# Two decoder layers with a mixture of experts: TensorE's code of the wide items moved behind the layer loop

## The edit

The two-way branch on the kind at the head of an item becomes an explicit one. The code of the small items follows it directly, ends in a branch to the common end, and the common end and the item loop's own branch follow. The code of the wide items is written behind the end of the layer loop, is entered by the branch from the item's head, and ends in a branch back to the common end. The program leaves the layer loop by a branch over it. The products, their waits and the other engines' code are as before.

```diff
                     pe.wait_ge(xg_ready, turn)
-                    with pe.If(kind < NARROW_KINDS):
+                    item_head = nc.cur_bb
+                    pe.br_lt(kind, NARROW_KINDS, on_true="small_item", on_false="wide_item")
+                    with nc.body("small_item", valid_engines=(mybir.EngineType.PE,)):
                         with pe.If(odd < 1):
                             with pe.If(kind > TINY_KINDS - 1):
                                 narrow_matrix(0, 0, EVEN, even_full)
...
                             narrow_item(downs, g, turn)
                         with pe.Else():
                             tiny_item(downs, g, turn)
-                    with pe.Else():
-                        with pe.If(odd < 1):
-                            wide_matrix(0, 0, EVEN, even_full)
-                            wide_matrix(1, 2, UP, even_full)
-                        with pe.Else():
-                            wide_matrix(0, 0, ODD, odd_full)
-                            wide_matrix(1, 2, ODD_UP, odd_up_full)
-                        wide_item(downs, g, turn)
+                        pe.br("item_end")
+                    nc.switch_bb("item_end", parent=item_head)
                     pe.wait_ge(placeT_ready, g + 1)
                     gather(range(4, KB))
                     pe.wait_ge(plan_ready, l + 2)
...
                         scatter_halves()
                     with pe.Else():
                         scatter_whole()
+            last = nc.cur_bb
+            pe.br("all_done")
+            with nc.body("wide_item", parent=item_head, valid_engines=(mybir.EngineType.PE,)):
+                with pe.If(odd < 1):
+                    wide_matrix(0, 0, EVEN, even_full)
+                    wide_matrix(1, 2, UP, even_full)
+                with pe.Else():
+                    wide_matrix(0, 0, ODD, odd_full)
+                    wide_matrix(1, 2, ODD_UP, odd_up_full)
+                wide_item(downs, g, turn)
+                pe.br("item_end")
+            nc.switch_bb("all_done", parent=last)
```

## What the kernel has to compute

```python
D_MODEL, SEQ, DEPTH, N_EXPERTS, BLOCK = 1024, 256, 2, 16, 128   # all float32

for l in range(DEPTH):
    y = hybrid_mixer(h, w_in[l], b_forget[l], g_dil[l], g_fox[l], w_out[l])   # attention
    h = layer_norm(DEEPNORM_ALPHA * h + y, ln1_g[l], ln1_b[l])
    y = grouped_moe(h, w_router, b_router, w_gate[l], w_up[l], w_down[l])
    h = layer_norm(DEEPNORM_ALPHA * h + y, ln2_g[l], ln2_b[l])

# grouped_moe: top group of 4 experts, then the top 2 experts inside it for each token;
# tokens are gathered by expert, and for each block of an expert's tokens:
def expert_block(args):
    xblk, e = args
    a = jax.nn.silu(xblk @ w_gate[e]) * (xblk @ w_up[e])    # w_gate[e], w_up[e]: 1024 x 1024
    return a @ w_down[e]                                    # w_down[e]: 1024 x 1024
# the results, times their gates, are added back to the tokens' rows
```

## Where the time went without the edit

| what | before |
|---|---|
| time, median of 3 runs | 1264.8 us (1263.79 to 1269.25) |
| the profiled execution's own time | 1266.32 us |
| its span | 1264.7 us |
| TensorE (PE) busy | 1080.1 us, 85% |
| share of DMA in the chain that ended last | 37% |
| share of PE in that chain | 58% |
| "issue" in that chain | 2% |
| packets of the two instruction queues | 24 (0.39 MB) and 14 (0.11 MB) |
| mean granted TensorE clock | 0.931 |

### Its profile

The page is one execution under the profiler, slowest core; times in us unless marked ns, Lnnn a source line. Parts: engine busy times, 40 slices in busy tenths (PEclk is TensorE's granted clock), DMA queues, the critical chain, the costliest instruction groups (busy, mean ns, idle before and its releaser), DMA issues.

```text
span 1264.7 us, 17818 instructions
## 1 busy us (share of the span) xinstructions
PE 1080.1 (85%) x6272; PEld 561.6 (44%) x6273; DVE 349.0 (28%) x848; ACT 186.1 (15%) x376; POOL 4.6 (0%) x13
## 2 busy tenths in 40 slices
PE   7999978999976779668899999999999877666695
PEld 4776544444432334233467655444444333232342
DVE  1664641111111111111375555212012111111113
ACT  3233310000010000001223321101010000100000
POOL 0000000000000000000000000000000000000000
PEclk9999988999998879889899998999999988888888
DMA  9914399999999999999961436459999999999995
GB/s 375 406 67 189 123 407 415 418 425 428 428 427 429 425 430 428 428 389 425 419 275 56 154 131 259 195 211 420 426 409 429 429 426 429 427 429 428 429 405 216
DMA packets 37030, 444.61 MB, mean 352 GB/s; under 512 B 4352, under 2 KB 4608, under 8 KB 6144
## 3 DMA queue, kind: packets, MB, share of 16 engines
q1 hardware_dynamic: 35840, 439.91, 83.3%
q0 software_dynamic: 1152, 4.19, 0.8%
HBM read 443.04 MB, written 1.05 MB: 351 GB/s over the span
## 4 chain that ended last, share of the span: by engine, by line
PE 58%; DMA 37%; issue 2%; DVE 2%; ACT 0%; DVEq 0%; SPq 0%
DMA ring<-in_w_down_dram 37%; PE lo L619 12%; PE lo L631 10%; PE acc L530 9%; PE acc L508 5%; PE lo L606 5%; PE lo L731 3%; PE acc L594 3%; PE acc L692 2%; PE lo L594 1%; PE acc L492 1%; PE acc L572 1%; PE lo L560 1%; PE lo L549 1%; PE lo L547 1%
## 5 line engine op out<-in xcount | busy, mean ns | idle before, releaser
L631 PE MATMUL lo<-ring,work 128*32 128x512 f32 x2096 | 262.3, 642 | 135.6 <-DMA ring<-in_w_down_dram 125.2
L631 PEld LDWEIGHTS lo<-ring,work 128*32 128x32 f32 x2096 | 85.7, 115 | 289.9 <-DMA ring<-in_w_down_dram 140.6
L619 PE MATMUL lo<-ring,work 128*64 128x512 f32 x800 | 177.4, 599 | 7.6 <-DMA ring<-in_w_down_dram 4.2
L606 PEld LDWEIGHTS lo<-work,h 128*128 128x128 f32 x1152 | 144.2, 200 | 77.5 <-issue 73.8
L606 PE MATMUL lo<-work,h 128*128 128x128 f32 x1152 | 162.7, 292 | 10.6 <-issue 8.7
L530 PE MATMUL acc<-ring 128*128 128x256 f32 x512 | 116.5, 381 | 0.0
L619 PEld LDWEIGHTS lo<-ring,work 128*64 128x64 f32 x800 | 57.0, 138 | 122.4 <-issue 116.4
L530 PEld LDWEIGHTS acc<-ring 128*128 128x128 f32 x512 | 95.7, 190 | 18.8 <-issue 6.4
L1099 ACT ACTIVATE work<-lo 64x512 f32<-64x512 f32 x24 | 14.2, 593 | 484.8 <-PE lo L631 484.8
L1466 DVE COPY work<-lo 128x512 f32<-128x512 f32 x24 | 16.6, 692 | 225.4 <-PE lo L631 225.4
L692 PE MATMUL acc<-work 64*128 64x512 f32 x264 | 66.4, 621 | 0.9
(11 more groups left out here) (205 smaller groups left out, 704.2 us busy)
## 6 DMA issues: line engine op xcount, KB each, us to landing
ring<-in_w_gate_dram SPq DMA_DIRECT2D x64, 2048.0 KB, 18.8
ring<-in_w_up_dram SPq DMA_DIRECT2D x64, 2048.0 KB, 25.4
ring<-in_w_down_dram SPq DMA_DIRECT2D x48, 2048.0 KB, 24.6
ring<-in_w_in_dram SPq DMA_DIRECT2D x24, 1024.0 KB, 26.4
work<-in_w_down_dram SPq DMA_DIRECT2D x16, 1024.0 KB, 26.6
ln_gb<-in_w_down_dram SPq DMA_DIRECT2D x16, 1024.0 KB, 28.5
ring<-in_w_out_dram SPq DMA_DIRECT2D x8, 1024.0 KB, 28.7
ln_gb<-in_ln_dram POOLq DMA_DIRECT2D x8, 512.0 KB, 11.3
```

The costliest lines, as they stand in the source:

```text
L606: mm = nc.tensor.matmul(lo[:, 2 + k // 4, (k % 4) * P:(k % 4 + 1) * P], h[:, t, k * P:(k + 1) * P], place_t[:, t], start=(k % 4 == 0 and t ...
L619: mm = nc.tensor.matmul(lo[half * W:(half + 1) * W, bank, :], lhsT, slot[:, at:at + 512], start=start, stop=stop, skip_group_check=True)
L631: return nc.tensor.matmul(lo[at * T:(at + 1) * T, bank, :], lhsT, slot[:, col:col + 512], start=start, stop=stop, skip_group_check=True)
```

## Expected

Expert-weight transfers were taken to bound the kernel where the change acts, except at the start of layer 1's experts (TensorE). 1264.8 - 0.5 (saving) + 0.5 (cold entry) gave about 1264.8 us, range 1260 to 1270 us.

## Timing with the edit

Run time stayed within half a per cent, up by 0.39%.

The changed kernel takes 1270.87 us (median of 13 runs, 1268.84 to 1272.05) against 1264.8 us before; the ratio is 1.0039, with a 95% interval of 1.0025 to 1.0053, and the medians differ by 6.1 us. The profiled span went from 1264.7 to 1270.4 us.

A forecast was written before the change was run, and what follows sets the result against it.

The forecast's parts named there:

- The saving in layer 0: Layer 0's first item, between down product and gather: 3.54 us of idle may go, worth 0 to 1 us at the end.
- The price of a cold entry: Wide item's entry: fetching its code costs TensorE 3.5 to 5 us, at even odds that it is cold at all.
- So the loss is absorbed: Behind the wide item: TensorE's 17.55 us wait at 951.41 us absorbs the loss unless DMA runs dry; 0 to 2 us.
- The other side: Wide item: both far branches cold (5.21 + 3.54 us), DMA dry behind it, 1273 us; slower by over 0.5%: 0.14.
- The way back into the common end: Branch back from the wide item's code: the 3.5 to 5 us loss of a cold entry perhaps again.

## Afterwards

### Why the prediction was wrong

The forecast was no change, 1264.8 us with 1260 to 1270 us as the range; the kernel took 1270.87 us, 6.1 us more (ratio 1.0039, 1.0025 to 1.0053).

**The main cause.** The one wide item of this input enters code that TensorE does not have at hand. The wait for it made the item free its slots late, so that the transfers of the expert weights ran dry behind it (3 GB/s between 931 and 937 us). TensorE idled 5.40 us before the wide item's first product, where it had idled not at all, and ran the item's gate and up products in 30.04 instead of 27.68 us, as the granted clock was down at 0.50 (1.2 GHz) behind the pause: 7.76 us. The profiled execution came to the item 2.50 us early, so 5.26 us were left behind it, and 5.7 us stand at the end of the span. That it is a fetch shows in the instruction queue, which moved 4 packets between 880 and 960 us where the kernel before moved none. With a prefetch hint for the wide code ahead of the item loop the idle was 0, and the kernel took 1267.08 us. With the same far branches but the wide code inside the item loop it was 0 too; that kernel took 1271.42 us, as it paused 3.41 us in layer 1's first items instead. In the Trainium skill, "Runtime: NRT & Kernel Launch", section "Instruction fetch mechanics", it is stated that a taken branch whose target is not in the window of code held forces a fetch of the target before execution goes on, and that code comes in blocks of 16 KiB. The trace agrees with both: the pause and the packets stand at the entry, and 24 packets carry 0.39 MB, some 16 KB each.

**The saving in layer 0: not contradicted, not measured.** The prediction had the 3.54 us of idle behind the first item's down product vanish, in a stretch where DMA never rests, and gave them 0 to 1 us. They vanished, and DMA went from 423 to 428 GB/s between 183 and 351 us. What they were worth at the end no run shows. The changed kernel came to the wide item 2.50 us early (883.04 against 885.54), but an execution of the old code with 4.01 us of idle at that place in layer 0 came there at 882.88 us.

**The price of a cold entry: a little under-sized, its chance too low, one term missing.** It was put at 3.5 to 5 us, at even odds that the entry is cold at all. It was 5.40 us. With nine wide items instead of one all nine paused, for 2.93 us or more each. The clock's share, 2.36 us, stood in no term of the sum.

**"So the loss is absorbed": the step that failed.** The prediction let 17.55 us, read as a wait of TensorE for a transfer behind the wide item, take up the loss, and put 0 to 2 us on it. That row is the transfer's way from issue (951.41 us) to landing; TensorE worked meanwhile and idled 1.48 us, so hardly any slack was there. Nor was the landing fixed: the transfer queues behind others, the first of which are issued when the wide item's down product has ended. That moved from 931.99 to 937.25 us, and the transfer took as long as before, 17.98 us. DMA was empty meanwhile: 3 GB/s between 931 and 937 us, 319 before. Behind this TensorE waits for DMA at every item (3.03, 7.64 and 9.15 us from 998 us on in the kernel before), so what DMA lost there was not made up. A pause of 6.55 us put ahead of the wide item into the kernel before, with its code in place, made it 7.2 us slower, and one of 18.74 us made it 20.4 us slower, the matmuls at the lower clock included (2.13 and 2.22 us). At this place a pause goes through nearly whole.

**The other side was named.** The prediction's strongest way to a slower kernel had DMA run dry behind the wide item, at 1273 us; that is what happened, with one cold branch and a slower clock in place of two cold branches. The way back into the common end cost nothing: the gather behind the down product followed it at once (937.22 us).

### What to carry to other kernels

A DMA row in the chain that ended last runs from a transfer's issue to its landing. Before calling it slack, read from the timeline how long the engine idled (here 1.48 of 17.55 us), and look up when the transfers in the queue are issued and who releases their slots: where that is the delayed work, nothing is absorbed. Code moved out of a loop for a rare case is paid for each time that the case comes, plus the matmuls at the lower clock behind the pause; weigh this by where the case falls in time. Here a saving of 3.54 us lay where DMA set the pace, and the cost lay where DMA waited for TensorE to free its slots.

### What was not expected of the hardware

- Code that had been fetched and run is fetched again: with nine wide items the instruction queue moved 50 packets instead of 24, though the loop of the small items ran from 200 to 600 us, in both the kernel before and the changed one, without one packet of that queue.
- Code that was not at hand had a price of several microseconds while weights streamed at 426 GB/s (5.40 us from the last scatter to the first wide product).
- Moving the jump over the wide code from the middle of an item to its end made a cold pause of 3.41 us in layer 1 as well, where the kernel before had none, and the wide item began 3.40 us later. Why the code ahead of one jump is there in time and that ahead of the other isn't, stays open, and so does which code TensorE keeps.
